# Two sample tiles' sums kept in PSUM across all mixed rounds, the last 48 prompt V rows moved into the first two rounds, and the last normalisation taken in groups

**Profiler page.** How to read it: one execution, slowest core, us unless ns; L and a number is a source line. 1 busy time by engine, 2 the same in 40 slices (tenths; PEclk the granted TensorE clock), 3 DMA queues, 4 the chain that set the end, 5 groups by cost and what they waited for, 6 DMA issues and landing times.

```text
span 3467.4 us, 44758 instructions
## 1 busy us (share of the span) xinstructions
PE 3012.8 (87%) x15342; PEld 2408.0 (69%) x15342; DVE 3007.1 (87%) x5561; ACT 964.9 (28%) x1636; POOL 1979.5 (57%) x1660
## 2 busy tenths in 40 slices
PE   8899995777995047786999899999999999999995
PEld 5464442554485036666899789888989999898985
DVE  5359879997999988787999799989899999989999
ACT  1310010563011038785131222222213122222211
POOL 0005777433657668885544545566566667766662
PEclk9799998999998569998999999999999999999998
DMA  8108999545899806558888878789999999999995
GB/s 277 42 26 286 394 396 402 170 129 215 317 352 409 346 11 138 122 122 267 274 299 281 306 271 315 271 325 326 352 323 357 335 345 350 338 346 326 348 331 197
DMA packets 449490, 956.71 MB, mean 276 GB/s; under 512 B 193648, under 2 KB 220400, under 8 KB 448752
## 3 DMA queue, kind: packets, MB, share of 16 engines
q0 software_dynamic: 184320, 671.17, 53.5%
q1 hardware_dynamic: 264944, 282.56, 24.3%
HBM read 902.24 MB, written 51.38 MB: 275 GB/s over the span
## 4 chain that ended last, share of the span: by engine, by line
PE 36%; DVE 11%; DMA 4%; issue 3%; POOL 1%; ACT 0%; SPq 0%; DVEq 0%; POOLq 0%; ACTq 0%
PE twin L1333 18%; PE twin L1344 18%; DVE peer_sb L1792 1%; DVE xln L1792 1%; POOL big L685 1%; DVE ul_sb L1575 1%; DVE vl_sb L1581 1%; DVE xln L1827 1%; DMA late_sb<-in_pu,idx_sb 1%; DVE gate_sb L1815 1%; DMA xln<-in_pu,idx_sb 1%; DVE xln L1781 1%; DMA spread_gates<-big 1%; DVE late_sb L1781 1%; DVE al_sb L1820 1%
## 5 line engine op out<-in xcount | busy, mean ns | idle before, releaser
L1333 PE MATMUL twin<-xh_sb,uh_sb 128*128 128x320 f32 x2048 | 471.1, 311 | 45.5 <-DVE ul_sb L1575 39.0
L1333 PE MATMUL twin<-xl_sb,uh_sb 128*128 128x320 f32 x2048 | 469.8, 311 | 0.0
L1333 PE MATMUL twin<-xh_sb,ul_sb 128*128 128x320 f32 x2048 | 469.2, 311 | 0.0
L711 POOL DMA_INDIRECT late_sb<-in_pv,idx_sb x212 | 303.7, 1433 | 178.2 <-DVE xln L1792 62.4
L1344 PE MATMUL twin<-vh_sb,ah_sb 128*128 128x512 f32 x1280 | 394.9, 390 | 3.4 <-issue 3.4
L1344 PE MATMUL twin<-vl_sb,ah_sb 128*128 128x512 f32 x1280 | 394.4, 389 | 0.0
L1344 PE MATMUL twin<-vh_sb,al_sb 128*128 128x512 f32 x1280 | 394.2, 389 | 0.0
L711 POOL DMA_INDIRECT late_sb<-in_pu,idx_sb x210 | 293.5, 1398 | 176.0 <-DVE big L1781 116.9
L1333 PEld LDWEIGHTS twin<-xh_sb,uh_sb 128*128 128x128 f32 x2048 | 345.9, 189 | 51.6 <-issue 47.8
L1333 PEld LDWEIGHTS twin<-xh_sb,ul_sb 128*128 128x128 f32 x2048 | 345.3, 189 | 0.0
L1333 PEld LDWEIGHTS twin<-xl_sb,uh_sb 128*128 128x128 f32 x2048 | 345.3, 189 | 0.0
(11 more groups left out here) (264 smaller groups left out, 6250.7 us busy)
## 6 DMA issues: line engine op xcount, KB each, us to landing
u_raw<-in_ut SPq DMA_DIRECT2D x128, 512.0 KB, 7.1
v_raw<-in_pv SPq DMA_DIRECT2D x128, 512.0 KB, 9.0
spread_gates<-wbuf SPq DMA_DIRECT2D x5, 4096.0 KB, 20.8
spread_gates<-big SPq DMA_DIRECT2D x5, 4096.0 KB, 20.9
gate_sb<-spread_gates SPq DMA_DIRECT2D x64, 320.0 KB, 6.2
big<-spread_gates SPq DMA_DIRECT2D x64, 320.0 KB, 5.1
wbuf<-in_dft_sample SPq DMA_DIRECT2D x4, 2048.0 KB, 20.4
xln<-in_x SPq DMA_DIRECT2D x10, 512.0 KB, 7.5
```

The lines of the kernel that those rows point to most:

```text
L711: pool.indirect_dma_start(ring[k], None, (pu, pv)[v], bass.IndirectOffsetOnAxis(ap=idx[:, NG_P + g, c:c + 1], axis=0))\
L1333: last = nc.tensor.matmul(act_psum[e % 2][:, h, 0:HN], lhs[k_u][:, k, :], rhs[:, k, h * HN:(h + 1) * HN], start=(k == 0 and rhs is xh and ...
```

**Timings so far.**

| what | value |
|---|---|
| median of three runs | 3473.86 us |
| the profiled execution: its own time, span of its trace | 3469.63 us, 3467.4 us |
| TensorE matmuls busy | 3012.8 us (87%) |
| VectorE busy | 3007.1 us (87%) |
| ScalarE, GpSimd busy | 964.9 us (28%), 1979.5 us (57%) |
| U products (three groups of line L1333) | 471.1 + 469.8 + 469.2 us |
| V products (three groups of L1344) | 394.9 + 394.4 + 394.2 us |
| adds from PSUM to `xn` (L1827) | 160 of 1213 ns, 191.5 us |
| mean granted clock of TensorE | 0.943 |

**Task.**

```python
eidx = jnp.take_along_axis(cidx, pos, axis=-1)     # 8 heads x 16 experts of each token
g = jax.nn.softmax(best, axis=-1)
act = jax.nn.gelu(jnp.einsum('td,thkd->thk', xc, u[eidx]))
coef = g * act
return jnp.einsum('thk,thkd->td', coef, v[eidx])
...
x = layer_norm(DEEPNORM_ALPHA * x + peer(x, ...), ln2_g, ln2_b)
```

**Patch.**

- Tiles 0 and 1 of the dense five (`WHOLE`) have their own PSUM pairs for all 32 rounds and are added to `xn` once, at the end; three tiles a round are still added. `acc` and the order of the V sums change accordingly.
- The last 48 V rows of the prompt's second tile (`LATE`) leave `fill` and are added in rounds 0 and 1, from four buffers; that tile's normalisation and store follow there. The 768 gathered rows of the sample share rounds 2 to 31. The five-buffer ring serves 512 of them, where it served 256. The pieces of the held tiles' retrieval move to rounds 3 to 21.
- Before the first U products ScalarE no longer waits for the stored gates, and some loads are issued in another order.
- The final normalisation goes in six groups of one or two tiles, the first in the last round.

```diff
+WHOLE = 2
...
-HALF_AT = [0, 6, 12, 17, 22, 27, 32]
+HALF_AT = [2, 7, 12, 17, 22, 27, 32]
+LATE = 48
+FILLED = 2 * NG_P * 128 - LATE
...
-PIECES_AT = [7] * 5 + [0] + [6] * 5 + [5]
-HELD_AT = [0, 6]
+PIECES_AT = [0, 0, 0] + [5, 4, 4, 4, 5, 4, 5, 4] + [0] + [4, 3] * 5
+HELD_AT = [2, 12]
...
-PHASE_2 = (NH - 1) * 2 * NSLOT
+PHASE_2 = NH * 2 * NSLOT
...
+LAST = [*range(NT_P, NG), *(NG + t for t in (2, 3, 0, 1, 4))]
+LAST_PARTS = [(0, 2), (2, 3), (3, 4), (4, 5), (5, 7), (7, 8)]
 DVE_ORDER = ("p 1 1 1 1 1 1 g0 1 l0 1 1 1 u3 g1 v0 l1 1 1 v1 g2 v2 l2 v3 u4 1 1 g3 1 l3 1 u5 1 1 u6 1 1 "
-             "a0 a1 1 1 a2 1 1 1 a3 *")
+             "n 1 1 m a0 1 1 1 a1 *")
...
-        acc = [twin[2], twin[3], twin[0], twin[1], twin[2]]
+        acc = [twin[2], twin[3], twin[1], twin[0], twin[1]]
...
+            if q < HALF_AT[0]:
+                a, b = (LATE * (q + n) // HALF_AT[0] for n in range(2))
+                return [("late", m) for m in range(a, b)] + [("norm", 0)] * (q == HALF_AT[0] - 1)
...
-            ends = [total * (r + 1 - mine[0]) // len(mine) - sum(pieces[mine[0]:r + 1]) for r in mine]
+            share = [2 if r < NR - 1 else 1 for r in mine]
+            ends = [total * sum(share[:r + 1 - mine[0]]) // sum(share) - sum(pieces[mine[0]:r + 1]) for r in mine]
...
             load_u(1)
-            sp.wait_ge(held_out, 16 * NH)
-            load_held(0)
+            store_gates(ND - 1, 1)
+            for rows, v in zip(gains_m, (ln2_g, ln2_b)):
+                sp.dma_start(rows, v.partition_broadcast(P)).then_inc(gain_in[2], 16)
             for e in range(ROUND):
                 load_v(0, e)
-            store_gates(ND - 1, 1)
+            sp.wait_ge(started, 1)
+            load_u(2)
             sp.wait_ge(g_out[1], 16 * (ND + 1))
             for c in range(2):
                 load_gates(c)
-            sp.wait_ge(started, 1)
-            load_u(2)
             for q in range(NR):
                 for e in range(ROUND):
                     if q:
                         load_v(q, e)
-                for n in range(1, NH):
-                    if q == HELD_AT[n]:
-                        load_held(n)
+                if q == HELD_AT[0]:
+                    sp.wait_ge(y_done, NT_P)
+                    sp.dma_start(out[P:2 * P, :], xn[:, 1, :]).then_inc(y_out, 16)
+                    sp.wait_ge(held_out, 16 * NH)
+                    load_held(0)
...
+                for n in range(1, NH):
+                    if q == HELD_AT[n] - 1:
+                        load_held(n)
+            sp.wait_ge(h_mm, NK - 2)
             for rows, v in zip(gains_s, (ln2_g, ln2_b)):
                 sp.dma_start(rows, v.partition_broadcast(P)).then_inc(gain_in[2], 16)
-            for t in range(NT_P, NT):
-                sp.wait_ge(y_done, t + 1)
+            for n, t in enumerate(LAST):
+                sp.wait_ge(y_done, NT_P + n + 1)
                 sp.dma_start(out[t * P:(t + 1) * P, :], xn[:, t, :]).then_inc(y_out, 16)
...
-            for n in range(2 * NG_P * NSLOT):
+            for n in range(FILLED):
...
-            pool.wait_ge(y_done, NT_P)
...
-            pool.wait_ge(y_out, 16 * NT_P)
+            pool.wait_ge(y_out, 16)
+            for m, (k, before) in enumerate(late_turns):
+                c = NSLOT - LATE + m
+                pool.wait_ge(row_used[k], before)
+                pool.sem_inc(slots_free, 1)
+                pool.indirect_dma_start(ring[k], None, pv, bass.IndirectOffsetOnAxis(ap=idx[:, 1, c:c + 1], axis=0))\
+                    .then_inc(row_in[k], 16)
...
+                if n == 2:
+                    pool.wait_ge(y_out, 16 * NT_P)
                     pool.sem_inc(slots_free, 1)
...
                 gelu(0)
+                if q == 0:
+                    act_e.wait_ge(g_out[1], 16 * (ND + 1))
+                    load_x(0)
                 gated_hi(0)
...
-                    pe.wait_ge(y_add, q * ND + (e + 3))
+                    pe.wait_ge(y_add, q * NA + (ND - 1 + e))
...
-            def sums(q):
+            def sums(q, first, final):
                 def part(t, e):
                     toks = slice(t * P, (t + 1) * P)
+                    begins = e == 0 and (t >= WHOLE or first)
+                    ends = e == ROUND - 1 and (t >= WHOLE or final)
                     for n, (lhs, rhs) in enumerate(((ah, vh), (ah, vl), (al, vh))):
                         for h in range(2):
                             last = nc.tensor.matmul(
                                 acc[t][:, 512 * h:512 * h + 512], lhs[:, e, toks],
-                                rhs[:, e, 512 * h:512 * h + 512], start=(e == 0 and n == 0),
-                                stop=(e == ROUND - 1 and n == 2))
+                                rhs[:, e, 512 * h:512 * h + 512], start=(begins and n == 0), stop=(ends and n == 2))
                     return last
                 def ready(e):
                     pe.wait_ge(vh_done, q * ROUND + (e + 1))
                     pe.wait_ge(vl_done, q * ROUND + (e + 1))
-                pe.wait_ge(y_add, q * ND + ND)
-                for t in range(2):
+                for t in range(WHOLE):
                     for e in range(ROUND - 1):
                         if t == 0:
                             ready(e)
                         part(t, e)
-                ready(ROUND - 1)
-                for t in range(2):
-                    part(t, ROUND - 1).then_inc(y_mm, 1)
-                for t in range(2, ND):
-                    if t < 4:
-                        pe.wait_ge(hid_done, q * ROUND + (t + 3))
-                    else:
-                        pe.wait_ge(y_add, q * ND + (ND + 1))
+                pe.wait_ge(hid_done, q * ROUND + (ROUND + 2))
+                for t in range(WHOLE, ND - 1):
                     for e in range(ROUND):
+                        if t == WHOLE and e == ROUND - 1:
+                            ready(e)
                         last = part(t, e)
                     last.then_inc(y_mm, 1)
-            def peer_round(q, j):
+                for t in range(WHOLE):
+                    last = part(t, ROUND - 1)
+                    if final:
+                        last.then_inc(y_mm, 1)
+                pe.wait_ge(y_add, q * NA + (ND + 1))
                 for e in range(ROUND):
-                    activations(q, j, e)
-                sums(q)
-            with pe.Fori(0, NR // U_SLOTS) as i:
-                for j in range(U_SLOTS):
+                    last = part(ND - 1, e)
+                last.then_inc(y_mm, 1)
+            def peer_round(q, slot, first=False, final=False):
+                for e in range(ROUND):
+                    activations(q, slot, e)
+                sums(q, first, final)
+            peer_round(0, 0, first=True)
+            with pe.Fori(0, (NR - 2) // U_SLOTS) as i:
+                for j in range(1, U_SLOTS + 1):
                     peer_round(i * U_SLOTS + j, j)
-            for j in range(NR % U_SLOTS):
-                peer_round(NR - NR % U_SLOTS + j, j)
+            peer_round(NR - 1, NR - 1, final=True)
...
-            fill(2 * NG_P * NSLOT)
-            for t in range(NT_P):
-                ln_stats(t)
-            ln_apply(4, 0, NT_P, y_done, 2, 32, gains_p)
+            fill(FILLED)
+            ln_stats(0)
+            ln_apply(4, 0, 1, y_done, 2, 32, gains_p)
...
-            def add(q, t):
-                dve.wait_ge(y_mm, q * ND + t + 1)
-                dve.wait_ge(y_add, q * ND + t + 1)
+            def add(q, k):
+                t = WHOLE + k
+                dve.wait_ge(y_mm, q * NA + k + 1 + (WHOLE if q == NR - 1 and t == ND - 1 else 0))
+                dve.wait_ge(y_add, q * NA + ND + k)
                 nc.vector.tensor_tensor(xn[:, NG + t, :], xn[:, NG + t, :], acc[t][:, :], ALU.add).then_inc(y_add, 1)
+            def add_whole(t):
+                dve.wait_ge(y_mm, (NR - 1) * NA + NA - 1 + t + 1)
+                nc.vector.tensor_tensor(xn[:, NG + t, :], xn[:, NG + t, :], acc[t][:, :], ALU.add)\
+                    .then_inc(wholes, 1)
+                dve.wait_ge(wholes, t + 1)
...
+            def late_row(m):
+                k, before = late_turns[m]
+                y = xn[:, 1, :]
+                dve.wait_ge(row_in[k], 16 * (before + 1))
+                if m:
+                    dve.wait_ge(row_used[late_turns[m - 1][0]], late_turns[m - 1][1] + 1)
+                nc.vector.scalar_tensor_tensor(out=y, in0=ring[k], scalar=coef_late[:, m:m + 1], in1=y,
+                                               op0=ALU.mult, op1=ALU.add).then_inc(row_used[k], 1)
+            def late_norm():
+                k, before = late_turns[-1]
+                dve.wait_ge(row_used[k], before + 1)
+                ln_stats(1)
+                ln_apply(5, 1, 2, y_done, 2, 64, gains_m)
...
+            def last_part(n):
+                a, b = LAST_PARTS[n]
+                own = slice(NT_P + a, NT_P + b)
+                for p in range(a, b):
+                    t = LAST[p]
```

(135 more changed lines are left out.)

**Predicted.** VectorE was taken to bound the fill and the tail, TensorE the mixed rounds. Fill -65 us, mixed rounds -5 and tail -8 summed to -78 us, so 3395 us, likely between 3368 and 3428 us.

**After the run.** Change in run time: +1.3%.

The changed kernel takes 3514.95 us (median of four runs, 3511.59 to 3527.14) against 3474.82 us of the kernel before in the same session: slower, ratio 1.0127 with a 95% interval of 1.0112 to 1.0142. The profiled execution took 3511.59 us, its span is 3509.8 us.

The account below looks back on a forecast made before the run.

Parts of the forecast that it names:

- The fill: Before the spreading, VectorE alone: 48 rows (61 us) and one tile's normalisation (4 us) leave the path, about -65 us.
- The end: After the last V products, VectorE alone: the grouped normalisation runs partly beside those products, -8 us.
- The 75 us of adds taken from VectorE: Mixed rounds: 62 adds leave VectorE, 65 us of rows return; worth little, as TensorE waited only 39.0 us for it.
- The earlier first U product: Start of the rounds: the first U product begins earlier, which may give back some 10 us.
- A smoother hand-over to the second held tile: Mixed rounds: the hand-over to the second held tile gains another 5 us.
- 10 us allowed for new waits: Mixed rounds: allowance for four buffers for 48 rows, that tile's store before round 2, and more rows through five buffers.
- the mixed rounds: Rounds where TensorE sets the pace (399.17 of 400 us busy); gains and new waits there sum to about -5 us.
- The way to a slower time that I named: Rows too slow: TensorE held 4 us in rounds 2 to 21, 15 in the first two; about 3490 us; slower 0.04.

**Why the prediction was wrong.**

The main cause of the slowdown is the supply of gathered rows: the change let five row buffers, instead of eight, serve rounds 12 to 21. VectorE, which takes the rows in program order among everything else, stood waiting for them, and TensorE for VectorE. In the changed kernel these ten rounds are 54.3 us longer than before (609.1 and 554.8 us), with 72.6 us of waits for rows on VectorE where there were 16.4. In the kernel before, five buffers to round 21, and nothing else changed, cost 43.1 us in rounds 12 to 21 of the trace and made the kernel slower by a ratio of 1.0089 (1.0066 to 1.0111; medians 3503.36 and 3473.67 us). In the changed kernel without the second held retrieval (the third gathered tile then takes the experts of the second), eight buffers instead of five from round 12 on took the time from 3503.42 to 3468.04 us.

The buffers are not the whole of it. I had forecast -78 us, and the traces show +42.4. Even with those eight buffers and a retrieval less to do, the kernel was only 7 us faster than the kernel before (3468.04 and 3475.14 us in that session). The start and the other rounds cost the rest.

- **The fill, forecast at -65 us**: right. The transposes ahead of the first U product begin 64.7 us earlier.
- **The end, forecast at -8 us from the grouped normalisation**: right. From TensorE's last product to the end it is 37.2 us in the kernel before and 29.8 after, and from the last round's first gate product to the end 7.1 us less. But in the change the last round also hands gathered rows to the rounds 27 to 30, and these took 6.6 us longer (228.7 against 222.1).
- **The 75 us of adds taken from VectorE are worth little, because TensorE hardly waits for it**: borne out. With the two tiles' sums in PSUM and the grouped normalisation, but the rows as before, the kernel took 3473.25 us, ratio 0.9994 (0.9978 to 1.0009). Its rounds 2 to 21 took 1142.3 us against 1145.7; VectorE's waits for V sums rose from 40.5 to 90.2 us.
- **The earlier first U product, forecast at -10 us**: it came 12.2 us sooner after the transposes, but the first gate product came 22.9 us later after it. VectorE stood 24.3 us at the third U block, whose load was queued behind the stored gates and the gains; the 48 V rows moved into rounds 0 and 1 were fetched only after the gates were stored, too. With the loads in the old order the block came 13.1 us earlier, but round 2 began only 2.8 us sooner after the first U product, since the moved rows were not there yet.
- **A smoother hand-over to the second held tile, forecast at -5 us**: a wait of VectorE of 10.9 us for that tile's scores is gone. What that is worth cannot be read by itself, because in the same rounds (2 to 11) the waits for rows rose by 27.2 us.
- **10 us allowed for new waits in the mixed rounds**: this step failed. With it the rounds were to bring -5 us; they, with the start, cost 114.2 us (-12.2 + 22.9 + 24.7 in rounds 0 and 1 + 16.6 in rounds 2 to 11 + 54.3 in rounds 12 to 21 + 7.9 in rounds 22 to 30). I had read TensorE's 399 of 400 busy microseconds as its own limit, and its 39 us of waits as the measure of what waits can do. But VectorE was nearly as full: in rounds 12 to 21 of the kernel before 51.2 us of work and 4.3 us of waits fill a round of 55.5 us. A new wait of VectorE has no more than these few microseconds to hide in. After the change 53.2 us of work and 7.3 us of row waits make 60.9 us with the little that is left.
- **The way to a slower time that I named**, rows too slow through the few buffers, 4 us in each of the rounds 2 to 21 and 15 us in the first two, 3490 us: that is what happened. Rounds 2 to 21 lost 70.9 us, 3.5 us each, and rounds 0 and 1 lost 24.7 us. With five buffers in place of four for the 48 moved V rows, rounds 0 and 1 were 9.8 us shorter; another 10.5 us is one wait for the first sample row that goes into the buffer of the prompt's tile, which is fetched only when that tile is stored. The mechanism was seen and given a chance of 4 in 100, though the diff showed that the five-buffer part had doubled. The 3490 us was still 25 us short, mostly since the start, counted there as a gain of 10 us, cost 10.7, and rounds 22 to 30, which it left out, cost 7.9.

How the rows run short can be estimated from the trace. A fetched row lands a median of 6.4 us after GpSimd issues it in rounds 12 to 21 of the changed kernel, and VectorE reads it in some 1.2 us. An estimate from these: a buffer comes round in about 8 us with its turn on GpSimd's queue, so five of them give one row every 1.6 us, while `DVE_ORDER` takes six rows one after another at the head of a round at 1.2 us each. On average the supply would suffice (25.6 rows in 56 us are one every 2.2 us); where rows follow one another it does not. The estimate gives the direction and not the size of the waits. From GpSimd's issue to the landing of a row in these rounds, in the changed kernel and then in the one with eight buffers from round 12 on and the second held retrieval left out:

```profile
DMA to landing us min/median/max: 4.4/6.4/12.5
```

```profile
DMA to landing us min/median/max: 4.5/7.2/15.1
```

Each row takes longer with eight buffers, and yet VectorE waits less for rows: 27.7 us, where it waited 92.1 with five buffers and the same work. GpSimd is not what runs out: with five buffers, in the changed kernel, it sat idle 188.9 us of these rounds until VectorE had read a buffer, with eight 114.1 us. The Trainium skill, "Perfetto Trace Analysis", section "Optimization Strategy", says that the same gap repeating on an engine that should be saturated can mean too few buffers for the next tile. The traces agree: 44 waits for rows, 72.6 us, in ten rounds with five buffers.

Open: rounds 2 to 11 (+16.6 us) and 22 to 30 (+7.9 us) were not tested by a run of their own. The traces show row waits of VectorE in both. In rounds 2 to 11, where five buffers served 21.3 rows a round and then 25.6, they rose from 40.4 to 67.6 us, while the wait of 10.9 us for the held tile's scores went; the balance of 16.3 us is about the difference. In rounds 22 to 30 they rose from 0.2 to 34.8 us, and 6.6 of the 7.9 us lie in rounds 27 to 30, which have about 28 rows each; with the PSUM sums alone, which keeps these 28 rows, the four rounds were longer too (233.2 us).

**What to carry to other kernels.**

Where two engines each fill a round to within a few microseconds, look at the waits of both before judging what one more wait costs: the engine that waits least in the profile may be held up by the other the moment its supply slips. When a change moves work into fewer rounds, count the transfers per round against the buffers that serve them, with the landing time of the trace, and for the runs in which they are consumed, not for the mean. Work taken from an engine that then waits for another buys little: some 48 us of adds left VectorE's rounds 2 to 21, and with the rows as before these rounds got 3.4 us shorter.

**What the runs showed of the hardware.**

The issue of a DMA by SyncE was not always short. The first DMA behind the last 4 MB store of gates kept SyncE for 18.72 us in the kernel after, where it was a load of the gains, and for 18.73 to 18.77 us in the three other traces with this order of loads (SyncE's queue in order of time: start us, us).

```profile
1527.08 0.40 SPq L546 DMA_DIRECT2D spread_gates<-big  x1
1527.52 18.72 SPq L581 DMA_DIRECT2D look_sb<-in_ln_g  x1
1546.28 0.46 SPq L581 DMA_DIRECT2D look_sb<-in_ln_b  x1
```

With the V blocks loaded ahead of that store and the gains last, it was the third U block.

```profile
1528.57 0.40 SPq L546 DMA_DIRECT2D spread_gates<-big  x1
1536.13 11.50 SPq L558 DMA_DIRECT2D u_raw<-in_ut  x1
```

Both ended shortly before the stored gates had landed (at 1546.2 and 1547.6 us; the store landed at 1548.2 and 1549.6 us). No run took the store away, so that it holds up what is issued behind it is likely and not shown.

GpSimd's fetches look short in a profile: in the kernel after, 1.39 us each on average for U rows into `late_sb`, while a row lands a median of 6.4 us after its issue in rounds 12 to 21. The Trainium skill, "Perfetto Trace Analysis", section "DMA Instruction — SWDGE (GPSIMD)", states that the profiler's end for such an instruction is the end of descriptor generation and not of the data movement. The trace agrees in that the landing comes some 5 us after the end; what the end marks no run here shows.
